# Turning cached index keys inside the score loop, reordering the list steps of a sparse decode layer, and staging 48 key gathers through four slots

### What is the reference?

```python
q, k, v, qi, ki, wi, bg, cg, h = project(rmsnorm(x, g_mix), w_in)        # one combined projection
...
s = jnp.einsum('bthd,bsd->bths', qi, ki)                                 # indexer: 8 heads x 32
s = jnp.einsum('bths,bth->bts', jax.nn.relu(s), wi) * INDEX_SCALE
idx = lax.top_k(jnp.where(k_pos <= q_pos, s, -inf), 256)[1]
k_sel, v_sel = cache[page_table[idx // 128], idx % 128]                  # gathered rows, 8 heads x 64
a = softmax(q @ k_sel * ATTN_SCALE + rel_bias[bucket(q_pos - k_pos)]) @ v_sel
...
b = bg * conv3(cg * h)
x = x + concat([a, b]) @ w_out
y = rmsnorm(x + square(relu(rmsnorm(x) @ w_up)) @ w_down)
```

### What was edited?

The transposes of the index keys go into the score loop: the first half one group in every second of the steps 1 to 15, the second half one group in each of the steps 41 to 48, all copied by ACT, into two tiles in place of one. The second gather is issued inside the loop. Two more value units use banks 6 and 7. The list steps and the splits of the weights stand in another order on PE and DVE; the comparison for ties is written in column order; the last count of the prompt's search writes its marks to another tile. 48 key gathers are staged in place of 32 (both pages of batches 1 and 2, the first of 3 and 4), through four slots in place of three, and begin at half-step 44 of the search in place of 42, so that 20 in place of 22 of them can stand in the search loop. The diff, cut to its core:

```diff
-    return 6 + (u - NFIRST) % 2 if NFIRST <= u < NE else u % NPB
-
-
-LIST_AFTER = {("cg", (0, 2)): 0, ("h", (0, 1)): 1, ("bg", (0, 0)): 2, ("cg", (1, 0)): 3,
-              ("h", (1, 0)): 4, ("bg", (1, 0)): 5, ("cg", (2, 0)): 6, ("h", (2, 0)): 7}
+    return 6 + (u - NFIRST) % 2 if NFIRST <= u < NE + 2 else u % NPB
+
+
+KX_AT = [{2 * g + 1: g for g in range(8)}, {41 + g: g for g in range(8)}]
+
+
+LIST_AFTER = {("cg", (0, 1)): 0, ("h", (0, 0)): 1, ("bg", (0, 0)): 2, ("cg", (1, 0)): 3,
+              ("h", (1, 0)): 4, ("h", (1, 2)): 5, ("bg", (1, 2)): 6, ("h", (2, 0)): 7}
 LISTED = [(0, 3), (3, DB)]
-STAGED = ([(b, t, 0) for b in (1, 2) for t in range(8)] + [(b, t, 1) for b in (1, 2) for t in range(0, 8, 2)]
-          + [(3, t, 0) for t in range(8)])
+STAGED = ([(b, t, kk) for kk in range(2) for b in (1, 2) for t in range(8)]
+          + [(b, t, 0) for b in (3, 4) for t in range(8)])
 STAGE_NO = {x: n for n, x in enumerate(STAGED)}
-FIRST_STAGED = 24
-STAGE_STEP = 42
+FIRST_STAGED = 32
+STAGE_STEP = 44
 LAST_OF_SLAB = {2: ("q", (3, 2)), 3: ("k", NT - 1), 4: ("bg", (0, 2)), 5: ("bg", (1, 2))}
 
 
...
         kx, _ = place(4096, MIXAT)
-        kiTc_, _ = place(4096, MIXAT + 4096)
-        kiTc = v3(kiTc_, a=32)
+        kiT = [v3(place(4096, p)[0], a=32) for p in (MIXAT + 4096, W0)]
...
-        bounce = [krow[:, 0, :], krow[:, 1, :], place(512, W0 + 9304)[0]]
+        bounce = [krow[:, 0, :], krow[:, 1, :], place(512, W0 + 9304)[0], span(XAT + SCW + 256, XAT + SCW + 768)]
...
         def bounce_filled(n):
 
-            return 16 * (n // 3 + 1)
+            return 16 * (n // 4 + 1)
 
         def bounce_emptied(i, before):
 
-            return (80, 64, 16)[i] + 16 * len(range(i, before, 3))
+            return (80, 64, 16, 16)[i] + 16 * len(range(i, before, 4))
 
...
-            sp.wait_ge(pj_ready, NFIRST)
+            sp.wait_ge(si_sum, 16)
             load_slab(2)
-            sp.wait_ge(si_sum, 16)
             sp.dma_start(cmpc_u, a["c_cmp"]).then_inc(cmp_in, 16)
...
             for b in range(1, DB):
                 if (b, 0, 0) in STAGE_NO:
-                    for i in range(3):
+                    for i in range(4):
                         sp.wait_ge(bounce_out[i], bounce_emptied(i, len(STAGED) if b == 3 else FIRST_STAGED))
                 staged_rows(b, 0)
                 near_page(b, 9 * b + 1, ck, kring, near_in[0], k_used)
...
             for it in range(NB - FIRST):
                 pool.wait_ge(ix_acc, IH * (it + 1))
+                if it == 2:
+                    pool.wait_ge(kx_turned, 8)
+                    pool.indirect_dma_start(kx, None, cki, bass.IndirectOffsetOnAxis(ap=pgidx[:, 1:2], axis=0)).then_inc(kx_in, 16)
                 dg = seg[it][:, SEGW[it] - P:SEGW[it]]
                 pool.affine_select(out=dg, in_=dg, compare_op=ALU.is_ge, fill=LOW, base=0,
                                    pattern=[[-1, P]], channel_multiplier=1).then_inc(causal_done, 1)
-            pool.wait_ge(kx_turned, 8)
-            pool.indirect_dma_start(kx, None, cki, bass.IndirectOffsetOnAxis(ap=pgidx[:, 1:2], axis=0)).then_inc(kx_in, 16)
 
...
                 b, t, kk = STAGED[n]
                 c = b * SLOTS + 2 * t + kk
-                pool.wait_ge(bounce_out[n % 3], bounce_emptied(n % 3, n))
-                pool.indirect_dma_start(bounce[n % 3], None, ck,
-                                        bass.IndirectOffsetOnAxis(ap=slotidx[:, c:c + 1], axis=0)).then_inc(bounce_in[n % 3], 16)
+                pool.wait_ge(bounce_out[n % 4], bounce_emptied(n % 4, n))
+                pool.indirect_dma_start(bounce[n % 4], None, ck,
+                                        bass.IndirectOffsetOnAxis(ap=slotidx[:, c:c + 1], axis=0)).then_inc(bounce_in[n % 4], 16)
 
...
                 act.activation(v, v, ACT.Relu).then_inc(ix_relu, 1)
                 if n % IH == 0 and 3 <= it < 3 + VEARLY:
                     unit(NFIRST + it - 3)
-            for half in range(2):
-                for g in range(0, 8, 2):
-                    if half:
-                        act.wait_ge(si_ready, 16)
-                    act.wait_ge(kx_turned, 8 * half + g + 1)
-                    act.activation(kiTc[:, 4 * g:4 * g + 4, :], bank(6).rearrange("p (a b) -> p a b", a=4), ACT.Copy).then_inc(kc_act, 1)
-                for n in range(16 * half, 16 * half + 16):
-                    act.wait_ge(si_ready, n + 1)
-                    if n >= 8:
-                        act.wait_ge(si_sum, (n - 8) // 4 * 2 + 2)
-                    act.activation(relu[:, n % 8, :], bank(4 + n % 4), ACT.Relu).then_inc(si_relu, 1)
+                for half in range(2):
+                    if n in KX_AT[half]:
+                        g = KX_AT[half][n]
+                        act.wait_ge(kx_turned, 8 * half + g + 1)
+                        act.activation(kiT[half][:, 4 * g:4 * g + 4, :], bank(6 if half else 6 + g % 2).rearrange("p (a b) -> p a b", a=4),
+                                       ACT.Copy).then_inc(kc_act, 1)
+            for n in range(32):
+                act.wait_ge(si_ready, n + 1)
+                if n >= 8:
+                    act.wait_ge(si_sum, (n - 8) // 4 * 2 + 2)
+                act.activation(relu[:, n % 8, :], bank(4 + n % 4), ACT.Relu).then_inc(si_relu, 1)
 
...
                 if k == 0 and t >= 2:
                     pe.wait_ge(pj_act, UCNT[u - 2])
+                if k == 0 and t < 2:
+                    pe.wait_ge(kc_act, 7 + t)
...
-                if NPB <= u < NFIRST or u >= NE + NPB:
+                if NPB <= u < NFIRST or u >= NE + 2 + NPB:
                     pe.wait_ge(pj_act if UNITS[u - NPB][2] == "act" else pj_dve, UCNT[u - NPB])
...
+            def turn_kx(half, g):
+
+                if g == 0:
+                    pe.wait_ge(kx_in, 16 * (half + 1))
+                    if half:
+                        pe.wait_ge(pj_act, UCNT[NFIRST + 2])
+                    else:
+                        pe.wait_ge(cols_ready, 2)
+                if half and g:
+                    pe.wait_ge(kc_act, 8 + g)
+                if not half and g >= 2:
+                    pe.wait_ge(kc_act, g - 1)
+                for k in range(4):
+                    kg = 4 * g + k
+                    i = pe.transpose(bank(6 if half else 6 + g % 2)[:, k * P:(k + 1) * P], kx[:, kg * P:(kg + 1) * P], ident)
+                i.then_inc(kx_turned, 1)
+
             for n in range(NIX):
                 it, h = divmod(n, IH)
                 if n >= 3:
...
                     i = pe.matmul(psum[:, 2 * (n % 3) + c // 512, 0:cw], qst4[it][:, h, :],
                                   kst4[:, k0 + c:k0 + c + cw], start=True, stop=True)
                 i.then_inc(ix_ready, 1)
+                for half in range(2):
+                    if n in KX_AT[half]:
+                        turn_kx(half, KX_AT[half][n])
                 if 2 <= it < 2 + VEARLY:
                     early_values(it - 2, h)
             pe.wait_ge(ix_acc, NIX)
             pe.wait_ge(pj_act, UCNT[NE - 1])
-
-            pe.wait_ge(wb_ready, 1)
-            for half in range(2):
-                pe.wait_ge(kx_in, 16 * (half + 1))
-                for g in range(8):
-                    q = 8 * half + g
-                    if q >= 2:
-                        pe.wait_ge((kc_act, kc_dve)[g % 2], q // 2)
-                    if half and g < 2:
-                        pe.wait_ge(si_relu, 16)
-                    for k in range(4):
-                        kg = 4 * g + k
-                        i = pe.transpose(bank(6 + g % 2)[:, k * P:(k + 1) * P], kx[:, kg * P:(kg + 1) * P], ident)
-                    i.then_inc(kx_turned, 1)
-                pe.wait_ge(kc_act, 4 * (half + 1))
-                pe.wait_ge(kc_dve, 4 * (half + 1))
-
...
+            pe.wait_ge(kc_act, 16)
...
+            for st in range(8):
+                half, y, kgh = st // 4, st % 4 // 2, st % 2
+                for x in range(2):
+                    b = 4 * x + 2 * half + y
+                    if st:
+                        pe.wait_ge(si_relu, 4 * st - 2 + 2 * x)
+                    for kk in range(4):
+                        r, e = 32 * kk, 64 * (kk % 2)
+                        i = pe.matmul(bank(4 + 2 * x + kk // 2)[e:e + 64, :], QiBD_[r:r + 32, b * 256 + kk * 64:b * 256 + kk * 64 + 64],
+                                      kiT[half][r:r + 32, kgh * 16:kgh * 16 + 16, (2 * x + y) * 32:(2 * x + y) * 32 + 32],
+                                      start=True, stop=True, skip_group_check=True)
+                        if kk % 2:
+                            i.then_inc(si_ready, 1)
+                if st:
+                    sums(st - 1)
+            sums(7)
 
...
             for u in range(NE, len(UNITS)):
+                if u == NE + 2:
+                    pe.wait_ge(sc_out, 1)
                 unit(u)
                 kind, x, e = UNITS[u]
                 if (kind, x) == ("h", (3, 0)):
                     slot_masks()
                 if (kind, x) == ("k", 6):
```

(75 more changed lines are left out.)

### Where does the old version spend its time?

The page is one execution under the profiler, slowest core; times in us unless marked ns, Lnnn a source line. Parts: engine busy times, 40 slices in busy tenths (PEclk is TensorE's granted clock), DMA queues, the critical chain, the costliest instruction groups (busy, mean ns, idle before and its releaser), DMA issues.

```text
span 1765.9 us, 29058 instructions
## 1 busy us (share of the span) xinstructions
PE 1681.8 (95%) x11176; PEld 1389.6 (79%) x11176; DVE 858.6 (49%) x1841; ACT 655.6 (37%) x1374; POOL 617.6 (35%) x715
## 2 busy tenths in 40 slices
PE   7898999998989989999899999999999999999998
PEld 5553365498976666665656899999999999999997
DVE  4582788877566667776213433223232323232414
ACT  4464587666614544444211222212121212122223
POOL 1100232677754677776031404022222222030400
PEclk9898999999999999999899999999999999999999
DMA  8201032124488766666800002020201111111102
GB/s 250 73 32 49 4 119 75 52 68 142 152 274 305 259 210 207 207 190 182 313 13 0 1 22 75 1 96 0 73 22 48 48 48 48 48 48 48 60 1 102
DMA packets 78182, 174.82 MB, mean 99 GB/s; under 512 B 10426, under 2 KB 26542, under 8 KB 77824
## 3 DMA queue, kind: packets, MB, share of 16 engines
q1 hardware_dynamic: 56704, 101.69, 16.9%
q0 software_dynamic: 21376, 71.75, 13.5%
HBM read 152.53 MB, written 20.88 MB: 98 GB/s over the span
## 4 chain that ended last, share of the span: by engine, by line
PE 76%; DVE 9%; issue 6%; POOL 4%; DMA 3%; ACT 1%; DVEq 0%; SPq 0%; POOLq 0%; ACTq 0%
PE psum L1903 7%; PE psum L1901 7%; PE psum L1890 7%; PE psum L1889 7%; PE psum L1891 7%; PE psum L1902 7%; PE psum L1830 7%; PE psum L1608 3%; PE psum L1725 2%; PE psum L1421 2%; PE psum L1763 2%; PE psum L1633 2%; PE psum L1747 2%; PE psum L1396 1%; PE psum L1706 1%
## 5 line engine op out<-in xcount | busy, mean ns | idle before, releaser
L1889 PE MATMUL psum<-n_hi,wup_hi 128*128 128x384 f32 (+1 forms) x768 | 251.4, 327 | 0.0
L1901 PE MATMUL psum<-h_hi,wdn_hi 128*128 128x384 f32 (+1 forms) x768 | 251.0, 327 | 0.0
L1890 PE MATMUL psum<-n_lo,wup_hi 128*128 128x384 f32 (+1 forms) x768 | 250.9, 327 | 0.0
L1891 PE MATMUL psum<-n_hi,wup_lo 128*128 128x384 f32 (+1 forms) x768 | 250.9, 327 | 0.0
L1903 PE MATMUL psum<-h_hi,wdn_lo 128*128 128x384 f32 (+1 forms) x768 | 250.4, 326 | 0.0
L1902 PE MATMUL psum<-h_lo,wdn_hi 128*128 128x384 f32 (+1 forms) x768 | 250.2, 326 | 0.0
L2538 DVE TENSOR_TENSOR h_lo<-h_full,h_hi 128x384 fp32r<-128x384 f32 (+1 forms) x96 | 111.6, 1174 | 262.4 <-ACT h_hi L1302 253.7
L1294 ACT ACTIVATE hrelu<-psum 128x384 f32<-128x384 f32 (+1 forms) x96 | 45.4, 472 | 501.4 <-PE psum L1891 501.4
L2543 DVE TENSOR_TENSOR x_region<-psum,x_region 128x384 f32<-128x384 f32 (+1 forms) x192 | 102.8, 536 | 252.9 <-PE psum L1903 251.8
L984 POOL TENSOR_TENSOR wup_lo<-wup_full,wup_hi 128x4096 fp32r<-128x4096 f32 x8 | 72.3, 9034 | 423.9 <-ACT wup_hi L1278 423.9
L1154 ACT ACTIVATE arena<-x_region,arena 128x384 bf16<-128x384 f32 (+2 forms) x192 | 166.7, 872 | 37.9 <-POOL arena L907 37.5
(11 more groups left out here) (330 smaller groups left out, 3067.0 us busy)
## 6 DMA issues: line engine op xcount, KB each, us to landing
wup_full<-in_w_up SPq DMA_DIRECT2D x8, 2048.0 KB, 8.1
wdn_full<-in_w_down SPq DMA_DIRECT2D x8, 2048.0 KB, 7.7
arena<-in_x_prompt SPq DMA_DIRECT2D x16, 512.0 KB, 10.7
k_scratch<-arena SPq DMA_DIRECT2D x32, 256.0 KB, 2.7
arena<-k_scratch SPq DMA_DIRECT2D x32, 256.0 KB, 4.4
arena<-in_w_in SPq DMA_DIRECT2D x3, 2048.0 KB, 8.4
arena<-in_w_in SPq DMA_DIRECT2D x12, 512.0 KB, 5.6
out<-arena SPq DMA_DIRECT2D x17, 256.0 KB, 4.0
```

What stands on the lines that cost most here:

```text
L1889: pe.matmul(b, wu_hi[:, k, col], n_hi[:, k, o:o + w], start=(k == 0), stop=False)
L1890: pe.matmul(b, wu_hi[:, k, col], n_lo[:, k, o:o + w], start=False, stop=False)
L1891: i = pe.matmul(b, wu_lo[:, k, col], n_hi[:, k, o:o + w], start=False, stop=(k == KT - 1))
L1901: pe.matmul(b, wd_hi[:, f, col], h_hi[:, hf, 0:w], start=(f == 0), stop=False)
```

### How fast was the old version?

| | |
|---|---|
| time, median of 3 runs | 1768.15 us (1763.78 to 1768.26) |
| time of the profiled execution | 1767.67 us |
| span of the profiled execution | 1765.9 us |
| PE busy, of the span | 1681.8 us, 95% |
| DVE, ACT, POOL busy | 858.6, 655.6, 617.6 us |
| 135 to 180 us (index scores): PE, DVE, ACT busy; PE clock | 38.83, 8.08, 20.84 us of 45; 0.91 |
| 510 to 515 and 515 to 520 us: PE busy | 2.32 and 1.73 us of 5 |
| 515 to 815 us (most of attention): PE, DVE, POOL busy | 276.02, 198.75, 199.71 us of 300 |
| 815 to 1766 us: PE busy | 933.73 us of 951 |
| POOL's staged gathers (L914) | 32, first at 389.9, last at 503.3 us |
| a DMA store of a staged slot, median from issue to landing | 2.7 us |
| ACT: one ReLU of 128x1024, one copy of 128x512 turned keys | 1.01 us, 0.60 us |

### What did the forecast say?

PE bounds the path to about 512 us, then the staged gathers set attention's start: 22 us later there, less 6 us inside attention, is 16 us slower, lowered to 13; 1781 us, 8 times in 10 between 1758 and 1796.

### Faster or slower?

The kernel now needs 0.81% more time.

The changed kernel takes 1783.31 us (median of 9 runs, 1776.68 to 1787.44) against 1768.21 us before (10 runs), a ratio of 1.0081, 95% interval 1.0063 to 1.0098: 15 us slower.

A forecast was written before the change was run, and what follows sets the result against it.

The forecast's parts named there:

- The direction and the size: Whole kernel: slower by 13 us, to 1781 us; chance of slower 0.64.
- The step that carried it: Before attention: the lead meets the staging, and the gathers, not PE, end last there.
- The rate behind the loop: Staged gathers after the search loop: 2.1 us each with four slots, against 2.46 us with three.
- The best case of 1.85 us: Staged gathers: round trip of gather and store serves four slots, 1.85 us each at best; 2.1 taken.
- The lead of the projections: PE's projections begin some 11 us earlier; reordered lists and tie comparison may add 2 or 3 us.
- the 5 us given back in the score loop: Score loop: of about 16 us gained, 5 us returned, as wide steps carry an ACT copy and four transposes each.
- The start of attention: Near page's transposes: near 540 us in place of 518.3, 15 us after the last gather is issued near 525.
- Attention: Inside attention: 16 gathers fewer on POOL save perhaps 6 us, since PE waits there for DVE.
- The sum: Whole kernel: 22 - 6 = 16 us slower, lowered to 13.
- 3 us of allowance: Whole kernel: 16 us slower lowered to 13 because the round trip may shorten.
- The way to the other side: Last staged gather keeps up with PE: 11 us arrive whole, attention adds 4, 1753 us; chance of faster 0.27.

### Why was the prediction right, and which of its terms were not?

The main cause of the measured outcome is the number of staged key gathers. Each gather that is left when the search loop ends puts the start of attention back by about 2 us, because attention's own first gathers (on GpSimd) and the first near page (on SyncE) are queued behind all of them. TensorE's remaining projections hid 12 of them without a wait, but not 20 or 28. The change raised them from 32 to 48, and 28 of the 48 came behind the loop. With 48 TensorE stood idle for 33.4 us, with 40 for 16.6 us, and with 32 for none of it (there it waits only for the near page, 5.6 us, as the kernel before did for 5.5 us); the times were 1783.31, 1765.61 and 1742.23 us against about 1767 us before. The new staging put alone into the kernel before gave 1800.51 us, 33 us slower.

- **The direction and the size: right.** 1781 us were forecast and 1783.31 us measured, which is 13 and 15 us slower. The step that carried it, that the gathers and not TensorE end last before attention, holds in every run.
- **The rate behind the loop: right.** 2.1 us a gather were taken, 2.03 us measured. The best case of 1.85 us, the old round trip shared by four slots, did not come, since the round trip of gather and store grew from 7.1 us with three slots to 8.1 us with four. The Trainium skill, page "DMA: Bandwidth & Descriptors", section "Anatomy of one DMA", gives a fit of 2.0 us plus the bytes over 436 GB/s for one DMA. The fit is for a DMA issued from GpSimd; for a gather of 256 KB it gives 2.6 us as an estimate. The median gather behind the loop landed after 4.3 us (and the median store, which SyncE issues and the fit does not cover, after 3.7 us), so the measured times decide, and the gathers lie above the fit.
- **The lead of the projections: too small.** 11 us from the scores and 2 or 3 us from the lists were forecast; 21.7 us were measured. What was mis-sized is the 5 us given back in the score loop for the copies and transposes put into it: the loop took the turned keys' transposes and 0.60 us copies without ending later (the score products began at 137.0 us, where the kernel before began its transposes at 138.4 us). The rest is 4 us gained between the value units and the end of the projections. There TensorE's waits for the one-hot matrices, from which the lists of slots are made, fell from 6.7 to 2.0 us.
- **The start of attention: 12 us too late.** 540 us were forecast and 528.0 us measured, since the search loop ended at 458 us and not at 466 us, and the last gather was issued at 514.7 us and not near 525 us. From it to the transposes 15 us were taken from the trace of before, and 13.3 us measured: SyncE no longer waits for the last store to land before it issues the near page.
- **Attention: wrong sign.** 6 us were to be saved by 16 gathers fewer on GpSimd. It took 5.4 us longer. TensorE's waits for VectorE's key copies there are 10.0 us in 16 waits before, with 32 and with 48 staged, so GpSimd's load was worth nothing. One new wait of 4.1 us, for rows read back from the scratch tensor, makes up most of the loss. It was 6.1 us with 48 through three slots and 3.9 us with the new staging alone in the kernel before, but 0.4 us before and 0.6 us with 40 staged. So it comes with the 48 and not with the other parts. The chain of waits shows the read that TensorE waits for: it took 13.4 us from issue to landing (13.1 us with the staging alone), against 9.6 us before and 7.9 us with 40. Why it is slower with 48 is not settled.
- **The sum** came out right in part by luck, because the last two errors nearly cancel. Forecast were 22 us at the start of attention, 6 us back inside it and 3 us of allowance, 13 us in all; the spans show 9.7 us at the start, 5.4 us more inside, and 2.8 us back between attention and the output projection, 12.4 us in all. The 3 us were allowed for a shorter round trip and not for what came back there, so that their sizes agree is chance too.
- **The way to the other side**, gathers that keep up with TensorE, would have needed 28 of them in the 32 us from the 20th to the end of the projections, 1.1 us each, where four slots gave 2.03 us.
- The idle time also cost clock. In the changed kernel the granted clock was 0.50 (1.2 GHz) from 500 to 520 us, with TensorE idle, and 0.65 from 520 to 540 us, and the first eight transposes of gathered keys took 1.94 us in place of 1.07 us. The Trainium skill, "TensorE: Matmul & The Clock Gate", section "What's actually happening", has 1.2 GHz as the idle clock; the trace agrees. From the near page's transposes to the first products that waited for VectorE's key copies the changed kernel took 9.4 us (528.01 to 537.39) in place of 8.5 us (518.27 to 526.78), so it is about 0.9 us of the 5.4 us that attention lost there.

### What carries over to other kernels?

Work that is moved off a stage into the time before it is free only until the producer's queue runs past the consumer's start: count how many items are left at the last point that paces them, multiply by the measured round trip divided by the slots, and compare with the time the other engine still needs. If several parts are changed together, try the one that lengthens a queue alone, and at half its dose: here the other parts were worth 25 us, and the extra staging cost 41 us on top of them and 33 us without them.

### What did the runs show of the hardware that was not expected?

- One VectorE instruction became 2.5 times as fast when it wrote its 2-byte tile in the order of memory and read the 4-byte one across it, in place of the reverse. The comparison for ties (128x2048, uint16 from f32) took 5.09 us with the write strided and the read in order, and 2.01 us with the read strided and the write in order. The groups by line, before and then after (busy us, mean ns, idle before):

```profile
L2169 DVE TENSOR_SCALAR arena<-x_region,arena 128x2048 uint16<-128x2048 f32 x1 | 5.1, 5093 | 0.0
```

```profile
L2176 DVE TENSOR_SCALAR arena<-x_region,arena 128x2048 uint16<-128x2048 f32 x1 | 2.0, 2011 | 0.0
```

- With one more slot, and so more transfers in flight, each transfer took longer, though the DMA rate was well below the 370 GB/s seen in attention: in the tail of staged gathers of the changed kernel the median gather landed after 3.8 us with three slots at 224 GB/s, and after 4.3 us with four at 254 GB/s. The median store took 3.0 and 3.7 us, but with the same four slots in the kernel before it took 3.3 us, so for stores the rise is less certain.
